# First state space step of a hybrid decoder kernel in another order: B's table ahead of the last u chunk, the taps' product copied out of its bank, scan halves among the conv products

## The chip, the cores and the metric

The kernel runs on all eight cores of one Trainium2 chip, each on its own share of the tokens, without exchange between them. The time is that of the slowest core on the device, in microseconds; the median of several runs is compared. A profile is one execution; its page and rows are of its slowest core, here core 5, unless another is named.

## The reference

One layer of a decoder: root mean square norm, one input projection to B, C, xc and u, a causal depthwise convolution of width 3 on C * xc gated by B, a state space group on u, an output projection, then a SwiGLU block and a last norm. What the change touches is the convolution and the state space group:

```
v     = c_g * xc
conv  = sum(conv_w[k] * v_ext[:, k:k + L] for k in range(3));  conv_out = b_g * conv
h_t   = lam_bar * h_(t-1) + b_bar u_t            (complex, 32 groups of 64 states, 16 inputs each)
y     = Re(c_mat h) + d_skip * u
ssm_out = gelu(y) * sigmoid(gelu(y) @ w_glu + b_glu)
```

Each core has one prompt of 2048 positions and 16 decode sequences of 8, together 2176 columns. The convolution and the state space group each have 512 channels.

## The kernel before

**Tiling.** Activations lie transposed, channels on partitions and 2176 positions along the row, in five chunks of 436 (the last 432 columns; `q` is 0 to 4). The scan works on blocks of 8 positions: in a block the outputs come from a product with taps (`KT`) and from the state at the block's start (`Z`, through `CH`); the states of the 256 blocks come from `e_prompt` (the input product through B's table `BLT`) and a scan over blocks. The 512 channels are four groups (`j` or `i`, 0 to 3), one state space step each.

**Banks.** TensorE writes to eight PSUM banks of 512 float32 columns. In the first part it goes round all eight (`eight`); in the state space part four of them (0 to 3, `four`) serve the projections, tables and outputs in turn, and 4 to 7 hold `e_prompt`'s result. `Banks.turn` makes a product wait for whoever last read the bank that it takes; so the order in which TensorE issues its products also settles for which reader each of them waits.

**Every engine's order is written out by hand**; engines meet only by semaphores, and each works its list strictly in order.

- TensorE (`tensor`): transposes (`tr`) and u chunks (`proj` of 12 to 15, 32 products a chunk); then `b_table(0, eight)` (L344, 32 products of 128 columns, four groups with a bank each), `e_prompt(0)` (L311), `k_table` (L359, the taps' product, 64 products in float32, one bank), and for each `q` a conv chunk `cx(0, q)` (L289, 16 products: xc into one bank, C into the next) followed, up to q = 2, by `b_table(q + 1, four)`. Then for each `i`: `bm(i - 1)` (the gate B, 40 products of L289, waits for the group's second tap, `TPV((j, 0))`), `y_out(i - 1)` (L376, L381), four chunks `cx(i + 1, 0..3)`, `e_prompt(i + 1)`, `cx(i + 1, 4)`.
- ScalarE (`scalar`): `ub` casts a u bank (L515), `mask` casts a bank of B's table to `BLT` (L526), `sines` makes the rotation's sine and cosine with a table load (L546 to L549), `angles` prepares them (L540), `xc` copies an xc bank to SBUF (L557), `halo` and `tap` begin the convolution (L563 to L577), and eight activations read the taps' bank into `KT` (L676).
- VectorE (`vector`): the tables `CLR` and `CLI` (L751); `vx(j, q)` multiplies a C bank by the copied xc (L830); `scan_part(j, hk, part)` for half `hk` of a group has part 0 (two products of 1024 columns out of e_prompt's banks, L865, L868), part 1 (two sums of 512, L871, L873), part 2 (four scans, L880), part 3 (two products of 1024, L885, L886) and part 4 (two sums of 510 columns to `Z`, L896, each followed by one of 2 columns, L899); `turn` and `unturn` (L813, L818) serve the next group's angles; `taps(j, 1)` and `taps(j, 0)` (L849) finish the convolution; `mix` (L839) multiplies it by the gate. Before the first scan, L994 adds the skip term to 64 columns of the taps' bank, in place.
- GpSimd (`gpsimd`): fills `KT` with zeros, loads weight columns in time with TensorE (L1101), and once the last B table is through clears `CH` (L1156) and builds it in four passes from `CLR` and `CLI` (L1163, L1165).

VectorE's list for group 0 is: taps' add; scan half 0, parts 0, 1, 2; `vx(0, 0)`; part 3; `vx(0, 1)`; `turn(1)`; part 4; `unturn(1)`; `vx(0, 2)`, `vx(0, 3)`, `vx(0, 4)`; then scan half 1 with `vx(1, 0)` to `vx(1, 3)` and the two taps between its parts. ScalarE's is: last u casts behind the sines, masks of table 0, zeros and start states in both `Z`, the eight reads of the taps' bank, then the xc copies with the masks between.

Of the kernel before, what the change touches and what calls it, by code (L numbers as in the profile page):

```python
# [80 lines left out]
def program(counts, known):  # L81
# [22 lines left out]
    with ExitStack() as st, nc.allow_non_contiguous_dma(reason="small param layouts"):  # L104
# [21 lines left out]
        ZR = [T("Z%d" % i, 125184 + i * 4352, [128, 2, 4, NC_], BF16) for i in range(2)]  # L126
        IDF = T("IDF", 123904, [128, 2, 128])
        G1B = T("G1B", 125184, [128, D])
        BDR = T("BDR", 67584, [128, 16, 32])
        NBDI = T("NBDI", 61472 + 2048, [128, 16, 32])  # L130
        COS = [T("COS%d" % i, 133888 + i * 8192, [128, 4, NCP]) for i in range(2)]
# [109 lines left out]
        w16 = lambda t: t[:, :].rearrange("p (a h) -> p a h", h=16)  # L241
        c4 = lambda o: h16(o).unsqueeze(2).to_broadcast([128, 16, 9, 16])
        l4 = lambda t: t[:, :, :].unsqueeze(3).to_broadcast([128, 16, 9, 16])
        kv = lambda b: PSUM[:, b, :].rearrange("p (j s h) -> p j s h", j=4, s=8)
        idf, idg = IDF[:, 0, :], IDF[:, 1, :]
        caf = [t[:, :, :].rearrange("p s c -> p (s c)") for t in CA]
        flat = lambda v: v[:, :, :].rearrange("p s c -> p (s c)")
# [6 lines left out]
        def tensor(e):  # L254
# [93 lines left out]

            def k_table():
                b = next(four)  # L350
                for w in BK.turn(b, "kt", KTA, "last"):
                    e.wait_ge(*w)
                e.wait_ge(*PP("nbd1"))
                e.wait_ge(*PV("cli"))
                for j in range(4):
                    for k in range(4):
                        pr = 4 * j + k
                        for lt, rt, last in ((BDR, CLR, 0), (NBDI, CLI, 1)):
                            mm = e.matmul(PSUM[32 * k:32 * k + 32, b, j * 128:(j + 1) * 128], lhsT=lt[:, pr, :],  # L359
                                          rhs=rt[:, pr, 0:8, :].rearrange("p s h -> p (s h)"), start=(last == 0),  # L360
                                          stop=(last == 1), tile_position=(0, 32 * k), skip_group_check=True)
                mm.then_inc(KTM.sem, KTM.up("kt"))
# [75 lines left out]
            for q, ts in enumerate((range(5), range(5, 8), range(8, 12), range(12, 17), ())):  # L438
                for t in ts:
                    tr(0, t)  # L440
                xt_ready(0, q)
                for j in range(4):
                    proj(eight, 12 + j, q, ub_sig(j), (j, q))
            b_table(0, eight)
            e_prompt(0)
            k_table()
            for q in range(5):
                cx(0, q)
                if q < 3:
                    b_table(q + 1, four)  # L450
            for i in range(4):
                if i:
                    bm(i - 1)
# [30 lines left out]
        def scalar(e):  # L484
# [172 lines left out]
            for t in range(12, 17):  # L657
                xts(0, t)
            ubs(3)
            sines(0)  # L660
            ubs(4)
            masks(0)
            e.wait_ge(*XNV((0, 16)))
            e.wait_ge(*LDH0(0))
            z_const(0)
            z_h0(0)
            z_const(1)
            z_h0(1)
            b = BK.of["kt"]
            e.wait_ge(*KTV("kt"))  # L670
            e.wait_ge(*PP("kt0"))
            for k in range(4):
                pq = slice(32 * k, 32 * k + 32)
                for e_ in range(2):
                    cs = slice(32 * k + 16 * e_, 32 * k + 16 * e_ + 16)
                    e.activation(out=KT[pq, :, :, cs], in_=kv(b)[pq], func=AF.Copy, scale=M_[e_][pq]).then_inc(  # L676
                        KTA.sem, KTA.up("last" if (k, e_) == (3, 1) else (k, e_)))
            for q in range(5):
                xc(0, q)
                if q == 0:  # L680
                    angles(1)
                if q < 3:
                    masks(q + 1)
            e.wait_ge(*LDCC(0))
            halo(0)
            for i in range(4):
                if i:
                    xc(i, 4)
                    halo(i)
                if 0 < i < 3:  # L690
                    angles(i + 1)
                if i == 3:
                    tap(3)
                if i:
                    gelu(i - 1)
                if i < 3:
                    tap(i)
                if i < 3:
                    xc(i + 1, 0)
                    xc(i + 1, 1)  # L700
                    if i:
                        z_h0(i + 1)
                    sines(i + 1)
                    xc(i + 1, 2)
                    xc(i + 1, 3)
# [41 lines left out]
        def vector(e):  # L747
# [172 lines left out]
            def act(f, q):  # L920
                lo, hi = CH5[q]
                b = BK.of["gu", f, q, 1]
                if f == 12 and q == 0:
                    for u in range(10, 16):
# [64 lines left out]
            tt(f4(CLR), f4(CLR), f4(CLP), SUB, "clr", "clp")  # L989
            tt(f4(CLP), c4(O_CI), l4(L9R), MUL, "clq", "clr")  # L990
            tt(f4(CLI), f4(CLI), f4(CLP), ADD, "cli", "clq")
            b = BK.of["kt"]
            e.wait_ge(*KTM("kt"))
            e.tensor_tensor(out=kv(b)[:, :, 0, :], in0=kv(b)[:, :, 0, :],  # L994
                            in1=pt_(O_DREP, 64).rearrange("p (j h) -> p j h", j=4), op=ADD).then_inc(
                KTV.sem, KTV.up("kt"))
            scan_part(0, 0, 0)
            scan_part(0, 0, 1)
            scan_part(0, 0, 2)
            vx(0, 0)  # L1000
            scan_part(0, 0, 3)
            vx(0, 1)
            turn(1)
            scan_part(0, 0, 4)
            unturn(1)
            vx(0, 2)
            vx(0, 3)
            vx(0, 4)
            for i in range(4):
                if i:  # L1010
                    first_half(i)
                scan_part(i, 1, 0)
                scan_part(i, 1, 1)
                if i < 3:
# [349 lines left out]
```

## Time and profile before

| what | us |
|---|---|
| median of 3 runs | 812.81 |
| the profiled execution's own time | 812.36 |
| its span on core 5, the slowest | 810.8 |
| spans of cores 0 to 7 | 809.8, 809.5, 810.0, 807.6, 806.9, 810.8, 809.3, 807.5 |

Times in rows are in us from the start of the core's span. In the rows of a timeline a line is a run of like instructions: start, length of the run, engine, line of the kernel, operation, tile written and tiles read, shape, how many, and in brackets how long the engine idled before it and whose end released it. Matmuls are pipelined, so that a run's length reaches some 0.15 us into the next run.

### The profile page before, as it was taken

Reading aid. Unit: us, or ns where it says so; the run is one execution under the profiler, and the core shown is the slowest. Engines: PE = TensorE matmul, PEld = TensorE weight load, DVE = VectorE, ACT = ScalarE, POOL = GpSimd, SP = SyncE. Lnnn points to the kernel's source line nnn. Section 1 sums busy time; section 2 is a strip of 40 time slices with the busy share of each in tenths; the row PEclk is TensorE's granted clock in tenths of the full one; section 3 lists DMA queues with packets and bytes.
Section 4 is the critical chain, followed back from the end, with each engine's and each line's share of the span. In section 5 each row is a group of like instructions: output and inputs, shape, how many; then the busy total and the mean of one; then the engine's idle time right before and its main releaser. Section 6 shows DMA issues by size and latency. Waiting matters only on the chain.

```text
span 810.8 us, 13091 instructions; the slowest of 8 cores (806.9 to 810.8 us)
## 1 busy us (share of the span) xinstructions
PE 756.8 (93%) x4876; PEld 394.5 (49%) x4876; DVE 370.5 (46%) x542; ACT 256.2 (32%) x488; POOL 63.0 (8%) x97
## 2 busy tenths in 40 slices
PE   1678798999799999999999999999999999999996
PEld 1345554555354555555555555555555444444442
DVE  4779669999955888212222222211222122323332
ACT  6686652544246445111111111111111121111111
POOL 3004060001100001010010100100100000000000
PEclk9998999999899999999999999999999999999999
DMA  8921112024435885423242242332420323322221
GB/s 215 324 59 22 32 14 41 15 40 65 94 75 212 272 255 161 84 51 68 39 70 49 40 78 40 52 66 40 72 46 1 101 104 108 104 104 104 103 97 60
DMA packets 24397, 72.51 MB, mean 89 GB/s; under 512 B 2832, under 2 KB 3856, under 8 KB 24336
## 3 DMA queue, kind: packets, MB, share of 16 engines
q0 software_dynamic: 10368, 24.12, 17.9%
q1 hardware_dynamic: 13680, 47.34, 17.3%
q8 instruction: 41, 0.67, 0.3%
q10 hardware_dynamic: 288, 0.21, 0.1%
q14 instruction: 20, 0.16, 0.1%
HBM read 77.60 MB, written 18.17 MB: 118 GB/s over the span
## 4 chain that ended last, share of the span: by engine, by line
PE 87%; DVE 4%; issue 3%; ACT 2%; DMA 2%; SPq 0%; DVEq 0%; ACTq 0%
PE PSUM L420 40%; PE PSUM L434 20%; PE PSUM L289 13%; PE PSUM L405 7%; DMA XR<-x 2%; PE PSUM L376 2%; PE PSUM L394 2%; PE PSUM L269 1%; PE PSUM L381 1%; DVE S L880 1%; PE PSUM L311 1%; ACT XT L503 1%; ACT JNK L486 1%; DVE XN L793 0%; ACT KT L676 0%
## 5 line engine op out<-in xcount | busy, mean ns | idle before, releaser
L420 PE MATMUL PSUM<-XT,WGU 128*128 128x436 bf16 (+1 forms) x1760 | 324.0, 347 | 0.0
L420 PEld LDWEIGHTS PSUM<-XT,WGU 128*128 128x128 bf16 x1760 | 171.9, 98 | 151.0
L928 DVE TENSOR_TENSOR ACT<-PSUM,SIL 128x436 bf16<-128x436 f32 (+1 forms) x110 | 67.2, 611 | 252.8 <-PE PSUM L420 252.3
L434 PE MATMUL PSUM<-WD,ACT 128*128 128x512 bf16 x748 | 161.6, 379 | 1.0 <-DVE ACT L928 1.0
L732 ACT ACTIVATE SIL<-PSUM 128x436 f32<-128x436 f32 (+1 forms) x110 | 58.7, 534 | 258.9 <-PE PSUM L420 258.8
L289 PE MATMUL PSUM<-XT,WIN 128*128 128x436 bf16 (+1 forms) x640 | 128.4, 362 | 7.0 <-DVE XT L807 2.7
L434 PEld LDWEIGHTS PSUM<-WD,ACT 128*128 128x128 bf16 x748 | 73.1, 98 | 89.5 <-issue 1.4
L289 PEld LDWEIGHTS PSUM<-XT,WIN 128*128 128x128 bf16 x640 | 63.7, 101 | 68.3 <-issue 19.9
L1088 DVE TENSOR_TENSOR X1R<-PSUM,X1R 128x512 f32<-128x512 f32 x34 | 23.5, 692 | 84.5 <-PE PSUM L434 84.5
L486 ACT ACTIVATE JNK<-X1R 128x1024 bf16<-128x1024 f32 x17 | 18.0, 1058 | 138.4 <-DVE X1R L1088 138.4
L405 PE MATMUL PSUM<-WOUT,MIX 128*128 128x512 bf16 x272 | 61.0, 379 | 0.0
L269 PE MATMUL PSUM<-IDB,XN 128*128 128x128 bf16 x272 | 22.0, 235 | 28.6 <-DVE XN L793 27.0
L405 PEld LDWEIGHTS PSUM<-WOUT,MIX 128*128 128x128 bf16 x272 | 26.1, 98 | 28.9
L1107 POOL DMA_DIRECT2D WGU<-wgu x22 | 11.6, 529 | 356.0 <-PE PSUM L420 255.0
L269 PEld LDWEIGHTS PSUM<-IDB,XN 128*128 128x128 bf16 x272 | 18.8, 105 | 34.1 <-issue 29.9
L1066 DVE TENSOR_TENSOR X<-PSUM,X 128x512 f32<-128x512 f32 x34 | 23.4, 687 | 12.1 <-PE PSUM L405 12.1
L486 ACT ACTIVATE XN<-X 128x1024 bf16<-128x1024 f32 x17 | 18.0, 1058 | 32.6 <-DVE X L1066 30.8
L376 PE MATMUL PSUM<-UB,KT 128*128 128x272 bf16 x144 | 22.9, 287 | 3.7 <-DVE ZPO L899 3.2
L783 DVE RECIPROCAL RS<-RS 128x1 f32<-128x1 f32 (+1 forms) x43 | 6.9, 159 | 36.8 <-ACT RS L491 36.8
L503 ACT CAST XT<-PSUM 128x512 bf16<-128x512 f32 x43 | 23.0, 589 | 2.0 <-PE PSUM L269 2.0
L1093 DVE SCALAR_TENSOR_TENSOR YO<-X1R,RS,G3B 128x1024 f32<-128x1024 f32 x17 | 21.8, 1284 | 2.7 <-DVE RS L783 2.4
L799 DVE SCALAR_TENSOR_TENSOR XN<-X,RS,G2B 128x1024 bf16<-128x1024 f32 x17 | 21.8, 1284 | 1.8
(131 smaller groups left out, 519.3 us busy)
## 6 DMA issues: line engine op xcount, KB each, us to landing
WGU<-wgu POOLq DMA_DIRECT2D x22, 512.0 KB, 5.1
XR<-x SPq DMA_DIRECT2D x17, 512.0 KB, 16.6
X<-x SPq DMA_DIRECT2D x17, 512.0 KB, 6.6
x_s<-X SPq DMA_DIRECT2D x17, 512.0 KB, 4.2
X1R<-x_s SPq DMA_DIRECT2D x17, 512.0 KB, 3.9
y<-YO SPq DMA_DIRECT2D x17, 512.0 KB, 2.9
WD<-wd POOLq DMA_DIRECT2D x22, 256.0 KB, 6.0
WIN<-win POOLq DMA_DIRECT2D x16, 256.0 KB, 5.4
```

The source lines that it names most:

```text
L269: mm = e.matmul(PSUM[:, b, kk * 128:(kk + 1) * 128], lhsT=XN[i][:, k * 128:(k + 1) * 128], rhs=IDB[:, :], start=True, stop=True)
L289: mm = e.matmul(PSUM[:, b, 0:hi - lo], lhsT=WIN[i][:, k, :], rhs=XT[:, k, lo:hi], start=(k == 0), stop=(k == 7))
L376: e.matmul(PSUM[:, b, 0:NC_], lhsT=KT[:, j, tau, :], rhs=UB[j][:, (s - tau) * NC_:(s - tau + 1) * NC_], start=(tau == 0), stop=False, skip ...
L405: mm = e.matmul(PSUM[:, b, :], lhsT=MIX[k][:, t * 128:(t + 1) * 128], rhs=WOUT[k][:, half * 512:(half + 1) * 512], start=(k == 0), stop=(k ...
L420: mm = e.matmul(PSUM[:, b, 0:hi - lo], lhsT=WGU[f % 3][:, gi, k, :], rhs=XT[:, k, lo:hi], start=(k == 0), stop=(k == 7))
L434: mm = e.matmul(PSUM[:, b, :], lhsT=ACT_[f][:, t * 128:(t + 1) * 128], rhs=WD[f][:, half * 512:(half + 1) * 512], start=(f == 0), stop=(f ...
L486: e.activation(out=junk, in_=x, func=AF.Square, accum_out=SS[ci][:, t:t + 1]).then_inc(SQ.sem, SQ.up((ci, t)))
L503: e.copy(out=XT[:, hh * 4:hh * 4 + 4, t * 128:(t + 1) * 128], in_=PSUM[:, b, :].rearrange("p (k c) -> p k c", k=4)).then_inc(XTA.sem, XTA. ...
L732: e.activation(out=SIL[n % 2][:, 0:hi - lo], in_=PSUM[:, b, 0:hi - lo], func=AF.Silu).then_inc(SLA.sem, SLA.up((f, q)))
L928: e.tensor_tensor(out=ACT_[f][:, lo:hi], in0=PSUM[:, b, 0:hi - lo], in1=SIL[(5 * f + q) % 2][:, 0:hi - lo], op=MUL).then_inc(ACV.sem, ACV. ...
L1066: e.tensor_tensor(out=xs, in0=PSUM[:, b, :], in1=xs, op=ADD).then_inc(X1V.sem, X1V.up((t, half)))
L1088: e.tensor_tensor(out=xs, in0=PSUM[:, b, :], in1=xs, op=ADD).then_inc(Y1V.sem, Y1V.up((t, half)))
```

## The change

TensorE issues B's table 0 ahead of the last u chunk's products, and the conv chunk 0 ahead of the taps' product; B's tables 1 to 3 follow the conv chunks 1 to 3, each one chunk later. The taps' bank is no longer changed in place: VectorE writes the sum of 64 columns to a tile `KTS` in SBUF and copies the other 448 there, which frees the bank; ScalarE's eight activations read `KTS`, two at a time behind each conv chunk's xc copy and masks. `KTS` lies in the room of the second `Z`, so that `z_const(1)` and `z_h0(1)` come after the last of the eight. ScalarE takes the masks of table 0 ahead of the sines. VectorE begins with `vx(0, 0)`, does the taps' sum and copy behind part 1, and does the second scan half of group 0 between `vx(0, 2)` and `vx(1, 0)`; the two taps follow `vx(1, 1)` and `vx(1, 2)`. The later groups keep their order.

```diff
+        KTS = T("KTS", 129536, [128, 512])
...
-                for w in BK.turn(b, "kt", KTA, "last"):
+                for w in BK.turn(b, "kt", KTV, "kt"):
...
                 xt_ready(0, q)
+                if q == 4:
+                    b_table(0, eight)
                 for j in range(4):
                     proj(eight, 12 + j, q, ub_sig(j), (j, q))
-            b_table(0, eight)
             e_prompt(0)
+            cx(0, 0)
             k_table()
-            for q in range(5):
+            for q in range(1, 5):
                 cx(0, q)
-                if q < 3:
-                    b_table(q + 1, four)
+                if q < 4:
+                    b_table(q, four)
...
             ubs(3)
+            masks(0)
             sines(0)
             ubs(4)
-            masks(0)
             e.wait_ge(*XNV((0, 16)))
             e.wait_ge(*LDH0(0))
             z_const(0)
             z_h0(0)
-            z_const(1)
-            z_h0(1)
+            xc(0, 0)
+            angles(1)
+            def kt(k):
...
+                    e.activation(out=KT[pq, :, :, cs], in_=kv(KTS[:, :])[pq], func=AF.Copy,
+                                 scale=M_[e_][pq]).then_inc(
...
+            e.wait_ge(*KTV("kt"))
+            e.wait_ge(*PP("kt0"))
+            for q in range(1, 5):
                 xc(0, q)
-                if q == 0:
-                    angles(1)
-                if q < 3:
-                    masks(q + 1)
+                if q < 4:
+                    masks(q)
+                kt(q - 1)
+            e.wait_ge(*KTA("last"))
+            z_const(1)
+            z_h0(1)
             e.wait_ge(*LDCC(0))
+            xc(1, 0)
             halo(0)
...
                 if i < 3:
-                    xc(i + 1, 0)
+                    if i:
+                        xc(i + 1, 0)
                     xc(i + 1, 1)
...
+            vx(0, 0)
+            scan_part(0, 0, 0)
+            scan_part(0, 0, 1)
             b = BK.of["kt"]
             e.wait_ge(*KTM("kt"))
-            e.tensor_tensor(out=kv(b)[:, :, 0, :], in0=kv(b)[:, :, 0, :],
+            kp, ks = kv(PSUM[:, b, :]), kv(KTS[:, :])
+            e.tensor_tensor(out=ks[:, :, 0, :], in0=kp[:, :, 0, :],
                             in1=pt_(O_DREP, 64).rearrange("p (j h) -> p j h", j=4), op=ADD).then_inc(
-                KTV.sem, KTV.up("kt"))
-            scan_part(0, 0, 0)
-            scan_part(0, 0, 1)
+                KTV.sem, KTV.up("kt0"))
+            e.tensor_copy(out=ks[:, :, 1:8, :], in_=kp[:, :, 1:8, :]).then_inc(KTV.sem, KTV.up("kt"))
             scan_part(0, 0, 2)
-            vx(0, 0)
+            vx(0, 1)
             scan_part(0, 0, 3)
-            vx(0, 1)
             turn(1)
             scan_part(0, 0, 4)
             unturn(1)
             vx(0, 2)
+            scan_part(0, 1, 0)
+            scan_part(0, 1, 1)
             vx(0, 3)
+            scan_part(0, 1, 2)
+            scan_part(0, 1, 3)
             vx(0, 4)
-            for i in range(4):
-                if i:
-                    first_half(i)
+            scan_part(0, 1, 4)
+            vx(1, 0)
+            vx(1, 1)
+            taps(0, 1)
+            vx(1, 2)
+            taps(0, 0)
+            vx(1, 3)
+            for i in range(1, 4):
+                first_half(i)
                 scan_part(i, 1, 0)
```

## Rows read from the trace of the kernel before

**Rows 1.** The page's busy time by engine, core 5 (us, share of the span, instructions)

```profile
PE 756.8 (93%) x4876; PEld 394.5 (49%) x4876; DVE 370.5 (46%) x542; ACT 256.2 (32%) x488; POOL 63.0 (8%) x97
```

**Rows 2.** Busy time of each engine by stretch, core 5, with granted clock

```profile
core 5: us, PE busy (x) PEld busy (x) DVE busy (x) ACT busy (x) POOL busy (x), PEclk, DMA share, GB/s
...
128.00:137.00 9.00, 6.67 (x29) 2.99 (x27) 7.71 (x10) 2.56 (x8) 0.74 (x2) 0.81 0.42 59
137.00:210.00 73.00, 72.49 (x661) 38.46 (x660) 70.87 (x100) 35.21 (x60) 7.40 (x14) 1.00 0.28 43
```

**Rows 3.** TensorE's timeline, core 5, 78 to 141 us

```profile
78.81 1.95 PE L344 MATMUL PSUM<-IDH,TB 128*128 128x128 bf16 x32
82.47 1.93 PE L311 MATMUL PSUM<-UB,BLT 32*128 32x256 bf16 x64 [1.70 <-ACT BLT L526]
...
86.28 3.12 PE L289 MATMUL PSUM<-XT,WIN 128*128 128x436 bf16 x16
...
92.08 1.16 PE L344 MATMUL PSUM<-IDH,TB 128*128 128x128 bf16 x16 [2.23 <-ACT KT L676]
...
94.83 4.12 PE L289 MATMUL PSUM<-XT,WIN 128*128 128x436 bf16 x16 [0.16 <-ACT BLT L526]
...
100.57 3.11 PE L289 MATMUL PSUM<-XT,WIN 128*128 128x436 bf16 x16
103.51 1.95 PE L344 MATMUL PSUM<-IDH,TB 128*128 128x128 bf16 x32
105.30 13.40 PE L289 MATMUL PSUM<-XT,WIN 128*128 128x436 bf16 x72
...
131.12 9.14 PE L289 MATMUL PSUM<-XT,WIN 128*128 128x436 bf16 x40 [2.33 <-DVE CA L849]
```

**Rows 4.** TensorE's timeline, core 0, the first gate product

```profile
131.04 7.51 PE L289 MATMUL PSUM<-XT,WIN 128*128 128x436 bf16 x40 [2.33 <-DVE CA L849]
```

**Rows 5.** ScalarE's timeline, core 5, 73 to 92 us

```profile
73.65 1.06 ACT L546 ACTIVATE COS<-SIN 128x1024 f32<-128x1024 f32 x1
...
78.08 1.76 ACT L515 CAST UB<-PSUM 128x432 bf16<-128x432 f32 x4
79.72 2.08 ACT L526 CAST BLT<-PSUM 128x512 bf16<-128x512 f32 x4
...
86.85 5.08 ACT L676 ACTIVATE KT<-PSUM,PARA 32x512 bf16<-32x512 f32 x8 [4.46 <-DVE PSUM L994]
```

**Rows 6.** VectorE's timeline, core 5, 86 to 131 us

```profile
86.47 0.23 DVE L994 TENSOR_TENSOR PSUM<-PSUM,PART 128x64 f32<-128x64 f32 x1 [2.58 <-PE PSUM L359]
86.71 1.23 DVE L865 TENSOR_TENSOR S<-PSUM,COS 128x1024 f32<-128x1024 f32 x1
...
90.57 2.44 DVE L880 TENSOR_TENSOR_SCAN S<-RR,S 128x256 f32<-128x256 f32 x4
92.92 0.58 DVE L830 TENSOR_TENSOR VX<-PSUM,XC 128x436 f32<-128x436 f32 x1
...
99.65 0.69 DVE L813 TENSOR_SCALAR COS<-SIN 128x1024 f32<-128x1024 f32 x1
...
101.59 1.22 DVE L818 TENSOR_TENSOR SIN<-SIN,COS 128x1024 f32<-128x1024 f32 x1
...
113.16 1.21 DVE L868 TENSOR_TENSOR S<-PSUM,SIN 128x1024 f32<-128x1024 f32 x1
114.48 1.69 DVE L871 TENSOR_TENSOR S<-S,S 128x512 f32<-128x512 f32 x1
116.09 2.38 DVE L873 TENSOR_TENSOR S<-S,S 128x512 f32<-128x512 f32 x1
...
128.28 2.48 DVE L849 SCALAR_TENSOR_TENSOR CA<-VX,PARA,CA 128x2176 f32<-128x2176 f32 x1
```

**Rows 7.** GpSimd's timeline, core 5, the building of CH

```profile
105.59 3.51 POOL L1156 MEMSET CH<- 128x4096 f32 x1 [25.54 <-PE PSUM L344]
...
113.73 1.89 POOL L1163 CAST CH<-CLR 64x2048 bf16<-64x2048 f32 x1 [0.51 <-POOL CH L1165]
115.78 2.15 POOL L1165 TENSOR_SCALAR CH<-CLI 64x2048 bf16<-64x2048 f32 x1 [0.16 <-POOL CH L1163]
```

**Rows 8.** Span and mean granted clock by core

```profile
core 0: 809.8 us, clock 0.987
```

More of the change, by code:

```diff
@@ L243, in program @@
         l4 = lambda t: t[:, :, :].unsqueeze(3).to_broadcast([128, 16, 9, 16])
-        kv = lambda b: PSUM[:, b, :].rearrange("p (j s h) -> p j s h", j=4, s=8)
+        kv = lambda t: t.rearrange("p (j s h) -> p j s h", j=4, s=8)
         idf, idg = IDF[:, 0, :], IDF[:, 1, :]
@@ L666, in scalar @@
             z_h0(0)
-            z_const(1)
-            z_h0(1)
[L669 to L672, printed above, removed]
+            xc(0, 0)
+            angles(1)
+            def kt(k):
                 pq = slice(32 * k, 32 * k + 32)
@@ L675, in scalar @@
                     cs = slice(32 * k + 16 * e_, 32 * k + 16 * e_ + 16)
-                    e.activation(out=KT[pq, :, :, cs], in_=kv(b)[pq], func=AF.Copy, scale=M_[e_][pq]).then_inc(
+                    e.activation(out=KT[pq, :, :, cs], in_=kv(KTS[:, :])[pq], func=AF.Copy,
+                                 scale=M_[e_][pq]).then_inc(
                         KTA.sem, KTA.up("last" if (k, e_) == (3, 1) else (k, e_)))
-            for q in range(5):
+            e.wait_ge(*KTV("kt"))
+            e.wait_ge(*PP("kt0"))
+            for q in range(1, 5):
                 xc(0, q)
-                if q == 0:
-                    angles(1)
-                if q < 3:
-                    masks(q + 1)
+                if q < 4:
[4 more added lines that the diff above has]
+            z_h0(1)
             e.wait_ge(*LDCC(0))
+            xc(1, 0)
             halo(0)
```

## The prediction

> **What bounds the kernel now.** I read the share of busy time first: TensorE is busy 93% of core 5's span, every other engine under half [rows 1]. So only TensorE's idle time and its slow clock can be won back, and the diff touches only the first state space step, some 73 to 140 us. The stretches say how much lies there [rows 2]: from 137 to 210 us TensorE is busy 72.5 of 73 us at full clock, while from 128 to 137 us it idles 2.3 us and its mean granted clock is 0.81, a mix of its two levels, 1.2 and 2.4 GHz. TensorE's timeline places the idle time by the brackets [rows 3]: 1.70 us before the input product of the scan (L311; ScalarE's casts of B's table are late), 2.23 us before the second B table (L344; its bank is the taps' product, held until ScalarE has read it eight times), 0.16 us behind that at 94.83, and 2.33 us before the first gate product (L289, `bm(0)`, at 131.12), which waits for VectorE's second tap. That is 6.4 us. The clock adds two terms: 16 products at 94.83 take 4.12 us where the same 16 at 100.57 take 3.11 [rows 3], and the 40 of `bm(0)` take 9.14 on core 5 and 7.51 on core 0 [rows 3, 4]. All that can be had is thus 6.4 + 1.0 + 1.6 = 9.0 us, and a few waits of under half a us: some 10 us, 1.2%. The order of VectorE's work sets how much comes.
>
> I lay the new order over core 5's timeline. A start on TensorE follows the end it waits for by about 0.15 us. 16 products of a conv chunk (`cx`) take 2.95 us start to start, a B table 1.8, `e_prompt` 1.85, the taps' product 1.95 [rows 3].
>
> **B's table ahead of the last u chunk.** The table started at 78.81 behind that chunk's 32 products (5.9 us), so it now starts near 73.0; both end at 80.8 as before. ScalarE has finished the previous chunk at 73.65, where the sines began [rows 5]. It now does first the four mask casts (2.08 us in their row, 1.9 from start to next start, to 75.55), then the sines with their table load (73.65 to 78.08 before, 4.43 us, now to 80.0), then the last u casts, 0.41 apart. `e_prompt` needs the second of these, done at 80.9, for its bank, and starts at 81.05 instead of 82.47: 1.4 us earlier. The four weight loads of GpSimd that wait for the last u chunk start about 2 us later; the first is needed at 108, so this costs nothing.
>
> **Chunk 0 ahead of the taps' product, and the copy.** `e_prompt` to 82.9, `cx(0,0)` to 85.85, taps' product to 87.8, `cx(0,1)` to 90.75. VectorE, its tables done, waits for `cx(0,0)` and does `vx(0,0)` from 86.1 to 86.7. Its first two scan parts take 3.75 us (86.71 to 90.57 with a short wait, [rows 6]), to 90.4. Then the taps are added and copied. The add of 64 columns is the old one (0.23). A copy of 448 columns out of a bank is in no row; the nearest is the product of 436 columns out of a bank, 0.58 us, and I take 0.6. Below, it can't be under the 0.23 of the 64 columns; above, I allow the 1.23 of 1024 columns; the next scan part would then be 0.6 us later. So the bank is free at 91.05, and the wait of 2.23 us for ScalarE's eight reads goes. What is late next is the ring of four banks. The second B table now turns over the banks of `cx(0,0)`, the taps, and `cx(0,1)`; its fourth group waits for `vx(0,1)`, which stands behind the four scans (2.35 us): 93.95, on TensorE 94.1. The third group ended near 92.5, so this new wait is 1.6 us. `cx(0,2)` runs 94.55 to 97.5.
> VectorE then does part 3 (two products of 1.15 us), `turn` and part 4 (99.65 to 101.59 before, 1.9 us) and `unturn` (1.15) [rows 6], and only then `vx(0,2)`, done at 99.85. The third B table's last group waits for it: a second new wait of 1.0 us. `cx(0,3)` runs from 100.45 to 103.4, the last table follows without a wait, since `vx(0,3)` is ready at 104.3 and needed at 104.75, `cx(0,4)` ends at 108.1, and `cx(1,0)` starts there. Before, it started 5.9 us behind 105.30, at 111.2. The gain at that point is 3.1 us.
> ScalarE's new order hides: after `angles(1)` it waits for the copy to 91.2. Queued behind that wait is `xc(0,1)`, done at 91.7, which costs TensorE's third group 0.2 us (in the 1.6 above, as the fourth waits anyway). The eight reads of the taps, 5.08 us in one piece before [rows 5], go two at a time behind the masks, 1.25 us each, into idle time; the last end at 108.8, and their reader, `y_out(0)`, starts past 133. If their cover were gone the whole price would be those 5.08 us. That they now read SBUF and no bank is in no row; at half as much again they still end by 111.
>
> **The second scan half among the conv products.** Before, VectorE was at its second product at 113.16, and the last tap (2.48 us) began at 128.28, behind which `bm(0)` could start [rows 6]. Now it begins at 99.75, and its scans and part 3 are done at 109.0, `vx(0,4)` at 109.5. Here GpSimd comes in. Its building of CH waits for the last B table, which ends at 105.3, 0.15 us earlier than before: a memset of 3.5 us to 108.9 and four passes of 1.9 us to about 118 [rows 7]. Two sums of 512 columns on VectorE that ran beside those passes took 1.69 and 2.38 us; each ended 0.5 us behind the end of a pass, while the product of 1024 columns out of a bank at 113.16 kept its 1.21 us, as in the 1.23 of 86.71 [rows 6, 7]. Undisturbed such a sum is 0.6 us, by half that product. In the new order these passes meet part 4 (109.45) and the taps. I take: the first sum waits for the first pass (111.0) and ends at 111.6; the second pass goes to 113.5 and holds the next short operation; the second sum slips in, to 114.2; the third pass holds the last short one to 116.15. So `vx(1,0)` ends at 116.75 instead of 111.9. TensorE needs it at 115.5, in the middle of `cx(1,2)`, and waits 1.4 us. The first tap waits for the fourth pass (118.1), and the second is done at 123.5.
> The Trainium skill, page "SBUF — State Buffer", section "Who interferes with whom", says that a VectorE instruction with two SBUF inputs is shut out by a GpSimd instruction that reads SBUF, for that instruction's whole length, and not by one that only writes. The stretched rows agree; no row here has a tap beside such a pass, and if the taps were exempt they would end some 0.8 us earlier, which changes nothing on TensorE.
>
> **The sum.** `bm(0)` starts at 114.0 + 2.95 + 1.4 + 2.95 + 1.85 + 2.95 = 126.1 instead of 131.12: 5.0 us. Its 2.33 us wait for the tap is gone, the tap being ready 2.6 us before. With no long wait just ahead I take it at full clock, another 1.6 us: 6.6 on core 5. From there both engines hold their old distance (VectorE reaches the next second half some 7 us after `y_out(0)` starts, as before), so it carries to the end. On core 0 `bm(0)` was at full clock already [rows 4], and its span is 809.8 [rows 8]; it gains 5.0 and perhaps 0.5 of VectorE's lag behind it. So the slowest core falls from 810.8 to about 804.4: 6.4 us. The profiled execution took 812.36 us, 1.56 more than its span; so 806.0, and with the median of the runs shown 0.45 above that execution, 806.4.
>
> **The rivals.**
> (a) Less contention: part 4 gets through before the passes or between them, `vx(1,0)` is ready at 111.9, and TensorE doesn't wait at 115.5. `bm(0)` starts at 124.7, and the gain is 1.4 us more, 8.0 on core 5: 805.0. For it: part 4 comes only 0.5 us behind the start of the first pass. Against: 0.5 us is late all the same.
> (b) More contention and no clock: every one of part 4's four operations waits out a pass. `vx(1,0)` ends at 118.8, the wait is 3.4 us, `bm(0)` starts at 128.1, and after such a wait its clock is low as before. The gain is 3.0 us: 809.8. For it: of the two stretched sums the second also waited out a pass though its engine was ready at 116.09, 0.3 us behind the pass's start in the row [rows 6, 7]. The same section of the Trainium skill ("SBUF — State Buffer", "Who interferes with whom") has whoever issues first hold the port to its end, which allows strict turns. Against: the passes wait for one another, and the 128x2 operation fits in a gap between two.
> (c) Slower: TensorE's clock. The new waits of 1.6 and 1.0 us lie close together at 92.5 and 99, among small products. If the clock falls at the first and stays at 1.2 GHz through `cx(0,2)`, the third table and `cx(0,3)`, this adds 2.95 + 1.8 + 2.95 less the 1.0 us hidden in the wait, 6.7; with `bm(0)` slow as well (1.6), 8.3 us are given back of 6.4: 1.9 slower, 814.7. It decides from 6.4 us of work done at half clock beyond what I assume. For it: behind the 2.23 us of waiting the clock did fall at 94. Against: it was back by 100.57, and the 1.70 us before 82.47 left the 16 products at 86.28 at full speed, 3.12 us [rows 3].
> (d) The change doesn't do what it says: the ring's new waits replace the old one whole. They sum to 2.6 us against 2.4 between 89 and 95, so that part is nearly null already in my sum; the gain must come from `e_prompt` (1.4), the clock, and the tap. It is inside the forecast's own range.
>
> **How the numbers follow.** Forecast 0.50, (a) 0.20, (b) 0.26, (c) 0.04; (d) is no case of its own. The predicted time is 806.4. The range takes (a), with 0.8 us under it for the lag on other cores, and (b) with 0.6 above: 804.2 to 810.4. Faster by over 2% (16 us, about what a measurement of this kernel can tell from no change) is out of reach, as 10 is all there is: 0.01. Slower by over 2% would need 20 us of half clock in (c): 0.01. Within: 0.98.
>
> **What would show it.** In the new trace: `e_prompt` about 1.4 us earlier; no wait of L344 for KT, instead waits for VX of about 1.6 and 1.0 us; Z sums at 109 to 114 stretched beside CH's passes; a wait for VX before 117; `bm(0)` starting near 126 with no wait for CA and taking 7.5 us; from `y_out(0)` on, the old pattern shifted by 6.6. I am wrong if `bm(0)` still waits for CA, if cores show half clock after 95, or if the shift shrinks after 150.

## The result, and the profile after

The changed kernel takes 807.42 us (median of 4 runs, 807.13 to 807.62), the kernel before 812.65 in the same call (median of 4): a ratio of 0.9935, 95% interval 0.9922 to 0.9948, so 5.2 us less. Against 2% that is no difference; the forecast was 806.4, inside a range of 804.2 to 810.4.

The changed kernel's profiled execution took 807.62 us. The spans of its cores lie between 800.7 and 806.1; core 0 is now the slowest, and core 5, the slowest before, has 805.1 (the page and the rows below are core 0's unless another is named):

```profile
core 0: 806.1 us, clock 0.988
...
core 5: 805.1 us, clock 0.989
```

The busy time by engine on its page, to be set against [rows 1]:

```profile
PE 752.6 (93%) x4853; PEld 393.5 (49%) x4876; DVE 373.4 (46%) x543; ACT 256.2 (32%) x488; POOL 63.0 (8%) x97
```

The stretches, for [rows 2]:

```profile
core 0: us, PE busy (x) PEld busy (x) DVE busy (x) ACT busy (x) POOL busy (x), PEclk, DMA share, GB/s
...
91.00:100.00 9.00, 7.14 (x77) 5.00 (x74) 9.00 (x17) 5.27 (x11) 0.00 (x0) 1.00 0.01 3
100.00:128.00 28.00, 26.48 (x225) 15.46 (x226) 26.67 (x27) 17.36 (x31) 13.48 (x9) 1.00 0.16 24
128.00:137.00 9.00, 9.00 (x77) 4.38 (x76) 7.95 (x13) 4.37 (x13) 0.53 (x1) 1.00 0.44 64
...
210.00:222.00 12.00, 8.69 (x129) 3.61 (x119) 10.85 (x22) 2.28 (x6) 0.00 (x0) 0.58 0.27 91
```

Two things are to be seen. From 91 to 137 us TensorE runs at its upper level, 2.4 GHz, throughout; VectorE has not a moment free from 91 to 100, so the new order has made it the engine that paces that part. And the last line, which lies far behind the change, shows a granted clock of 0.58, where the kernel before has 0.72 in the 12 us that lie around the same work (core 0, 214.3 to 226.3): there something was given back.

TensorE's timeline, for [rows 3] and [rows 4]:

```profile
81.76 1.93 PE L312 MATMUL PSUM<-UB,BLT 32*128 32x256 bf16 x64 [0.41 <-ACT UB L518]
...
94.85 0.61 PE L345 MATMUL PSUM<-IDH,TB 128*128 128x128 bf16 x8 [1.52 <-DVE VX L838]
...
100.75 0.61 PE L345 MATMUL PSUM<-IDH,TB 128*128 128x128 bf16 x8 [1.01 <-DVE VX L838]
...
117.15 4.58 PE L290 MATMUL PSUM<-XT,WIN 128*128 128x436 bf16 x24 [0.78 <-DVE VX L838]
...
123.52 10.45 PE L290 MATMUL PSUM<-XT,WIN 128*128 128x432 bf16 x56
```

The brackets say what became of the old waits: 1.70 before `e_prompt` is now 0.41; 2.23 for `KT` is replaced by 1.52 and 1.01 for `vx` (the ring of four banks: a table's product takes a bank that `vx` has to read first); 0.78 is new, for `vx(1, 0)`; and the 2.33 for the tap is gone, since the last row runs from `cx(1, 4)` (16 products) straight into `bm(0)` (40).

VectorE beside GpSimd's passes, in the place of the stretched sums of [rows 6] and the passes of [rows 7]:

```profile
91.24 0.61 DVE L1009 COPY KTS<-PSUM 128x448 f32<-128x448 f32 x1
...
110.33 2.02 DVE L904 TENSOR_TENSOR Z<-S,S 128x510 bf16<-128x510 f32 x1
112.27 1.84 DVE L907 TENSOR_TENSOR ZPO<-S,S 128x2 f32<-128x2 f32 x1
114.03 0.68 DVE L904 TENSOR_TENSOR Z<-S,S 128x510 bf16<-128x510 f32 x1
114.63 1.85 DVE L907 TENSOR_TENSOR ZPO<-S,S 128x2 f32<-128x2 f32 x1
116.40 1.12 DVE L838 TENSOR_TENSOR VX<-PSUM,XC 128x436 f32<-128x436 f32 x2
117.44 3.35 DVE L857 SCALAR_TENSOR_TENSOR CA<-VX,PARA,CA 128x2176 f32<-128x2176 f32 x1
```

```profile
109.91 1.88 POOL L1183 CAST CH<-CLR 64x2048 bf16<-64x2048 f32 x1 [0.19 <-POOL CH L1176]
111.96 2.13 POOL L1185 TENSOR_SCALAR CH<-CLI 64x2048 bf16<-64x2048 f32 x1 [0.17 <-POOL CH L1183]
114.57 1.89 POOL L1183 CAST CH<-CLR 64x2048 bf16<-64x2048 f32 x1 [0.48 <-POOL CH L1185]
116.62 1.90 POOL L1185 TENSOR_SCALAR CH<-CLI 64x2048 bf16<-64x2048 f32 x1 [0.16 <-POOL CH L1183]
```

A sum of two columns takes 1.84 and 1.85 us: no work of that size does (it takes 0.15 alone), it waits out a pass. Both end with one, at 114.11 and 116.48, where passes end at 114.09 and 116.46. The first sum of 510 columns and the tap, 0.68 and 2.47 us long alone, end about that much behind a pass's end (112.35 behind 111.79, 120.79 behind 118.52).

**Where the time went.** The cores start the stretch at different times, by when their loads of x are done: the last transposes ahead of the last u chunk begin at 59.7 to 65.1 us, another core being late in each execution. So I measure from those transposes on each core and take the mean over all eight cores of one profiled execution. `ep` is the start of `e_prompt(0)`, `y0` and `y3` those of `y_out(0)` and `y_out(3)`, glu the first product with `w_glu`, which follows the last gate product `bm(3)`. The rows with names like "half back" are the experiments below. All in us:

| kernel | to ep | ep to y0 | y0 to y3 | y3 to glu | glu to end | whole |
|---|---|---|---|---|---|---|
| before | 18.45 | 57.01 | 79.67 | 16.69 | 574.63 | 746.45 |
| changed | 17.06 | 52.05 | 79.97 | 17.58 | 574.59 | 741.25 |
| table back | 18.26 | 52.05 | 79.97 | 17.15 | 574.59 | 742.01 |
| bank read | 16.95 | 55.34 | 79.62 | 17.17 | 574.55 | 743.62 |
| half back | 17.08 | 57.12 | 80.00 | 17.04 | 574.57 | 745.81 |
| passes late | 17.08 | 51.13 | 79.98 | 16.68 | 574.56 | 739.44 |
| fills | 16.96 | 51.11 | 79.97 | 16.63 | 574.56 | 739.23 |
| ring | 16.89 | 55.05 | 79.98 | 17.11 | 574.57 | 743.60 |
| ring, passes late | 16.86 | 49.50 | 79.97 | 17.28 | 574.57 | 738.17 |
| before, fills | 18.30 | 53.50 | 79.70 | 16.86 | 574.57 | 742.92 |
| filled wait | 17.09 | 52.05 | 79.97 | 16.45 | 574.55 | 740.12 |
| ring, passes late, filled | 16.91 | 49.51 | 79.98 | 16.84 | 574.60 | 737.84 |

The first two lines give the account: -1.39 (B's table), -4.96 (up to `y_out(0)`), +0.30 and +0.89 behind it and -0.04 to the end, together -5.20, which is what the medians show (5.23). The change wins 6.35 us where it was made and loses 1.2 where it touches nothing.

### The profile page after: what moved, and what is told of

It reads as the page before. It is cut to its first block, busy times and chain, and to the rows that moved or that the text cites. A ratio compares the mean times of both kernels' runs of the same rounds, so it can differ in the third digit from the quotient of the medians.

```text
span 806.1 us, 13070 instructions; the slowest of 8 cores (800.7 to 806.1 us)
## 1 busy us (share of the span) xinstructions
PE 752.6 (93%) x4853; PEld 393.5 (49%) x4876; DVE 373.4 (46%) x543; ACT 256.2 (32%) x488; POOL 63.0 (8%) x97
## 4 chain that ended last, share of the span: by engine, by line
PE 88%; DVE 4%; issue 3%; DMA 2%; ACT 2%; SPq 1%; DVEq 0%; ACTq 0%
PE PSUM L421 40%; PE PSUM L435 20%; PE PSUM L290 13%; PE PSUM L406 7%; DMA XR<-x 2%; PE PSUM L377 2%; PE PSUM L395 2%; PE PSUM L270 1%; PE PSUM L382 1%; PE PSUM L312 1%; DVE S L888 1%; ACT XT L506 1%; ACT JNK L489 1%; PE PSUM L345 1%; DVE XN L801 0%
## 5 line engine op out<-in xcount | busy, mean ns | idle before, releaser
L290 PE MATMUL PSUM<-XT,WIN 128*128 128x436 bf16 (+1 forms) x640 | 125.0, 356 | 4.8 <-DVE XT L815 2.7
```

The source lines that it names most:

```text
L290: mm = e.matmul(PSUM[:, b, 0:hi - lo], lhsT=WIN[i][:, k, :], rhs=XT[:, k, lo:hi], start=(k == 0), stop=(k == 7))
```

## The experiments

Every expectation was on record before its kernel ran. Each ratio is to the kernel before in the same call, with its 95% interval. Experiments 1 to 4 had a before of 812.51 us, 5 to 8 of 813.05, and 9 to 11 of 812.83.

**1. B's table back behind the last u chunk.** The changed kernel, with

```diff
                 xt_ready(0, q)
-                if q == 4:
-                    b_table(0, eight)
...
+            b_table(0, eight)
             e_prompt(0)
```

and ScalarE's masks of table 0 behind the sines again.

> The changed kernel with B's table 0 behind the last u chunk again, and its masks behind the last u casts. Theory (sum of steps): e_prompt waits some 1.7 us again instead of 0.4, everything behind it is 1.4 us later, since VectorE's unbroken stretch starts behind cx(0,0): 808.8 against 807.4. Rival (the u chunk's order is hidden by later waits for VectorE): the new waits of 1.5 and 1.0 us in front of the B tables shrink, and the time stays within 0.3 us of 807.4.

Measured: 808.49 us, 0.9948 (0.9931 to 0.9964). TensorE's timeline has the wait of [rows 3] back:

```profile
79.61 1.93 PE L312 MATMUL PSUM<-UB,BLT 32*128 32x256 bf16 x64 [1.69 <-ACT BLT L528]
```

In the table `e_prompt` is 1.20 us later and nothing up to `y_out(3)` changes. So this part is worth 1.2 us at its place and 1.1 in the medians, a little under the 1.4 forecast.

**2. ScalarE reads the bank again, no copy.** The order stays; the sum of 64 columns is in place and the eight reads come in one piece.

```diff
-                for w in BK.turn(b, "kt", KTV, "kt"):
+                for w in BK.turn(b, "kt", KTA, "last"):
...
-                    e.activation(out=KT[pq, :, :, cs], in_=kv(KTS[:, :])[pq], func=AF.Copy,
+                    e.activation(out=KT[pq, :, :, cs], in_=kv(PSUM[:, BK.of["kt"], :])[pq], func=AF.Copy,
...
-            e.tensor_copy(out=ks[:, :, 1:8, :], in_=kp[:, :, 1:8, :]).then_inc(KTV.sem, KTV.up("kt"))
```

> The changed kernel without the copy: the skip term is added in the bank, and ScalarE reads the bank eight times in one piece ahead of xc(0,1). Theory: the eight reads take 5.1 us, from 91.4 to 96.5 on core 0; xc(0,1) and so vx(0,1) come behind them, VectorE idles some 3 us in front of vx(0,1), and all behind is 2.9 us later: 810.3. Rival (the ring's new waits replaced the old one whole): no more than 0.5 us later than 807.4.

Measured: 809.41 us, 0.9967 (0.9957 to 0.9978). TensorE's timeline, core 5:

```profile
93.25 2.31 PE L345 MATMUL PSUM<-IDH,TB 128*128 128x128 bf16 x24 [4.51 <-ACT KT L676]
95.34 4.11 PE L290 MATMUL PSUM<-XT,WIN 128*128 128x436 bf16 x16
```

The wait for `KT` is 4.51 us, the ring's two waits are not there, and behind it the clock falls: 16 products take 4.11 us where the changed kernel's take 3.11. `y_out(0)` comes 3.3 us later. The copy of 0.61 us, with the spreading of the eight reads that it allows, is thus worth 3.3 at its place: about 2.0 of waiting (4.51 less 1.52 and 1.01) and the rest by the clock. In the medians it is 2.0, less than the 2.9 expected: in the table 0.35 and 0.41 come back in the two stretches behind `y0`.

**3. The second scan half back behind the conv chunks.** VectorE's list of group 0 alone:

```diff
             vx(0, 2)
-            scan_part(0, 1, 0)
-            scan_part(0, 1, 1)
             vx(0, 3)
-            scan_part(0, 1, 2)
-            scan_part(0, 1, 3)
             vx(0, 4)
-            scan_part(0, 1, 4)
+            scan_part(0, 1, 0)
+            scan_part(0, 1, 1)
             vx(1, 0)
+            scan_part(0, 1, 2)
             vx(1, 1)
+            scan_part(0, 1, 3)
             taps(0, 1)
             vx(1, 2)
+            scan_part(0, 1, 4)
             taps(0, 0)
```

> The changed kernel with the second scan half of group 0 where it stood before, between vx(1,0) and the taps. Theory: bm(0) waits for the tap again, some 2.5 us, and starts 1.8 us later than in the changed kernel; where its clock is low behind that wait, 1.6 us more: 809.2 to 810.8. Rival (the tap was late only because the whole stretch was): the tap is ready in time, no wait, 807.4 or up to 0.8 less, as TensorE's wait of 0.78 us for vx(1,0) goes.

Measured: 812.0 us, 0.9991 (0.998 to 1.0002), above the 809.2 to 810.8 expected: with this part undone the median shows no gain any more, and the mean over the cores only 0.6 us. VectorE and TensorE, core 5:

```profile
113.69 5.25 DVE L888 TENSOR_TENSOR_SCAN S<-RR,S 128x256 f32<-128x256 f32 x4
```

```profile
119.59 1.63 PE L290 MATMUL PSUM<-XT,WIN 128*128 128x436 bf16 x8 [2.02 <-DVE VX L838]
...
128.73 9.20 PE L290 MATMUL PSUM<-XT,WIN 128*128 128x436 bf16 x40 [2.33 <-DVE CA L857]
```

The four scans take 5.25 us beside the passes (2.42 elsewhere), which the expectation had not counted. TensorE waits 2.02 us for the `vx(1, 1)` queued behind them and 2.33 for the tap, as before, and `bm(0)` runs at low clock. That is so on five cores; on cores 0 to 2 the clock falls already behind the 2.02 (8 products take 3.0 us instead of 1.63), and the wait for the tap is 0.99. So the 3 us that TensorE has won by some 105 us are worth nothing while VectorE's list ends the stretch; from `ep` to `y0` it is 57.12, the old 57.01.

**4. GpSimd's passes held until the second scan half is done.** One wait ahead of the four passes:

```diff
             e.wait_ge(*PV("cli"))
+            e.wait_ge(*LV(("p1", 0, 1)))
             for e_ in range(2):
```

> The changed kernel with GpSimd's four passes over CH held until part 4 of the second half is done. Theory (each VectorE operation with two operands in SBUF waits out a GpSimd pass): Z's sums fall to 0.69 and the short ones to 0.15 us, TensorE's wait of 0.78 us for VX goes, each tap now waits out up to 1.9 us of a pass but ends ahead of bm(0): 0.8 us less, 806.6. Rival (they are slowed by something else, such as ScalarE's halo and tap, which run at the same time): Z's sums stay at 2 us and the time at 807.4.

**5. Fills in place of the passes.**

```diff
-                e.tensor_copy(out=CH[ps, :, :, 0, cs], in_=CLR[ps, :, 1:9, :]).then_inc(CHP.sem, CHP.up((0, e_)))
+                e.memset(CH[ps, :, :, 0, cs], 0.0).then_inc(CHP.sem, CHP.up((0, e_)))
...
-                e.tensor_scalar(out=CH[ps, :, :, 1, cs], in0=CLI[ps, :, 1:9, :], scalar1=-1.0, scalar2=1.0, op0=MUL,
-                                op1=MUL).then_inc(CHP.sem, CHP.up("last" if e_ else (1, e_)))
+                e.memset(CH[ps, :, :, 1, cs], 0.0).then_inc(CHP.sem, CHP.up("last" if e_ else (1, e_)))
```

> The changed kernel with GpSimd's four passes over CH replaced by four fills of the same places with zeros; this leaves out the states' part of y. Theory (only a GpSimd operation that reads SBUF holds VectorE's second operand): the fills run beside part 4 and the taps without stretching them (0.69, 0.15 and 2.48 us), TensorE's wait of 0.78 us goes: 806.6. Rival (any GpSimd operation does): Z's sums and the short ones are stretched to the fills' ends, and the time stays at 807.4.

Measured: 805.69 us for experiment 4 (0.9922, 0.9903 to 0.9941) and 805.59 us for 5 (0.9911, 0.9894 to 0.9929), 0.9 and 1.0 below what was expected. Both take the 0.78 us of TensorE's wait away, and `y_out(0)` comes 0.92 and 0.94 us earlier. That is half of what they win. The other half is 0.90 and 0.95 us behind `y_out(3)`, where neither changes anything: it is the 0.89 that the changed kernel loses there, and no expectation had it. With the passes held back part 4's sums take 0.68 and 0.15 us, so ScalarE's work at that time, the rival, was not what stretched them. The fills, with which the kernel leaves out the states' part of `y`, show the mechanism best. VectorE and GpSimd with fills:

```profile
108.54 0.68 DVE L904 TENSOR_TENSOR Z<-S,S 128x510 bf16<-128x510 f32 x1
109.14 0.15 DVE L907 TENSOR_TENSOR ZPO<-S,S 128x2 f32<-128x2 f32 x1
...
113.81 2.47 DVE L857 SCALAR_TENSOR_TENSOR CA<-VX,PARA,CA 128x2176 f32<-128x2176 f32 x1
```

```profile
108.11 1.80 POOL L1183 MEMSET CH<- 64x2048 bf16 x1 [0.18 <-POOL CH L1176]
110.03 1.80 POOL L1185 MEMSET CH<- 64x2048 bf16 x1
```

GpSimd is about as busy as with passes (1.80 us each for 1.89, the last fill from 114.22 to 116.02, beside the tap), and the same operations beside it take 0.68, 0.15 and 2.47 us instead of 2.02, 1.84 and 3.35. What GpSimd reads is what stretches VectorE; that it writes is not. This is the rule of the Trainium skill, page "SBUF — State Buffer", section "Who interferes with whom", and the trace now agrees for the tap too, of which no row stood ahead of the prediction.

**6. Each `vx` ahead of the scan part that delayed it.** This goes at the ring's waits:

```diff
-            scan_part(0, 0, 2)
             vx(0, 1)
+            scan_part(0, 0, 2)
             scan_part(0, 0, 3)
+            vx(0, 2)
             turn(1)
...
-            vx(0, 2)
             scan_part(0, 1, 0)
-            scan_part(0, 1, 1)
             vx(0, 3)
+            scan_part(0, 1, 1)
```

with `xc(0, 1)` ahead of ScalarE's wait for the copy.

> The changed kernel with vx(0,1) ahead of the four scans, vx(0,2) ahead of turn, vx(0,3) between part 0 and part 1 of the second half, and xc(0,1) ahead of ScalarE's wait for the copy. Theory (VectorE, busy without a break from 87 to 126 us, sets the pace): the waits of 1.5 and 1.0 us in front of the B tables go, but TensorE gives them back in front of vx(1,0), whose wait grows from 0.8 to 2.5 us or more: 0.5 us less, 806.9. Rival (TensorE sets the pace): bm(0) starts 2.5 us earlier, 804.9.

Measured: 810.77 us, 0.9976 (0.9964 to 0.9988), 3.3 us slower than the changed kernel where it was to be faster. TensorE, core 0 and then core 4:

```profile
93.72 0.61 PE L345 MATMUL PSUM<-IDH,TB 128*128 128x128 bf16 x8 [0.19 <-DVE VX L840]
...
114.45 4.58 PE L290 MATMUL PSUM<-XT,WIN 128*128 128x436 bf16 x24 [3.34 <-DVE VX L840]
```

```profile
116.51 7.52 PE L290 MATMUL PSUM<-XT,WIN 128*128 128x436 bf16 x24 [3.34 <-DVE VX L840]
```

The wait of 1.52 fell to 0.19 as meant; the second, of 1.01, stayed at 0.97. But the tables end earlier, and the passes with them: the first begins 43.15 us behind the core's own start (104.02 less 60.87) instead of 45.25 (109.91 less 64.66). So they meet part 3 as well as part 4. VectorE, core 0:

```profile
104.42 2.91 DVE L896 TENSOR_TENSOR S<-S,SIN 128x1024 f32<-128x1024 f32 x1
...
107.78 1.85 DVE L906 TENSOR_TENSOR Z<-S,S 128x510 bf16<-128x510 f32 x1
109.55 0.15 DVE L909 TENSOR_TENSOR ZPO<-S,S 128x2 f32<-128x2 f32 x1
109.62 2.39 DVE L906 TENSOR_TENSOR Z<-S,S 128x510 bf16<-128x510 f32 x1
111.93 1.84 DVE L909 TENSOR_TENSOR ZPO<-S,S 128x2 f32<-128x2 f32 x1
```

Four of the five operations shown that read SBUF twice are stretched, and TensorE waits 3.34 us for the `vx(1, 0)` behind them. This is the prediction's rival (b), which put the wait at 3.4 and the time at 809.8. On cores 2, 4, 5 and 6 the clock falls too: the granted clock from 100 to 128 us is 0.88 there, and 24 products take 7.3 to 7.5 us instead of 4.58, the same wait of 3.34 standing before both. That is 2.7 to 2.9 us more on four of eight cores.

**7. The same with the passes held back**, that is 6 with the wait of 4.

> Both: the order of e6 and GpSimd's passes held until part 4 of the second half is done. Theory: with part 4 unstretched vx(1,0) is in time, and both gains come: bm(0) starts 2.8 us earlier than in the changed kernel, 804.6. Rival (the passes now hold both taps, and bm(0) waits for the second): bm(0) waits over 1 us for CA, and the time is 806 or more.

Measured: 805.14 us, 0.9902 (0.9885 to 0.9919). `y_out(0)` comes 49.50 us behind `e_prompt`, 2.55 earlier than in the changed kernel, and TensorE has no wait from 102.87 us to `y_out(0)`. So the new order is worth 1.6 us (51.13 to 49.50) once the passes are out of its way, and with them it cost 3.0 (52.05 to 55.05). It is now the taps and the passes that meet, off TensorE's path, and each stretches the other. VectorE, then GpSimd:

```profile
113.09 3.60 DVE L859 SCALAR_TENSOR_TENSOR CA<-VX,PARA,CA 128x2176 f32<-128x2176 f32 x1
...
117.13 3.59 DVE L859 SCALAR_TENSOR_TENSOR CA<-VX,PARA,CA 128x2176 f32<-128x2176 f32 x1
```

```profile
114.54 3.89 POOL L1186 CAST CH<-CLR 64x2048 bf16<-64x2048 f32 x1
118.59 3.88 POOL L1188 TENSOR_SCALAR CH<-CLI 64x2048 bf16<-64x2048 f32 x1 [0.16 <-POOL CH L1186]
```

**8. Fills in the kernel before.** The edit of 5 on the old kernel, to see how much of the tap's lateness was the passes.

> The kernel before with the four passes replaced by four fills; this leaves out the states' part of y. Theory (the passes stretched the two sums by 2.7 us, and the tap's lateness of 2.33 us is that): the sums take 0.69 us, bm(0) waits under 0.3 us and keeps its clock on every core: 2.3 us less on some cores and 3.9 on others, 809.7. Rival (the tap is late for the order alone): the wait stays over 1.5 us and the time within 1 us of the kernel before.

Measured: 808.58 us, 0.9947 (0.9928 to 0.9966), about 1 us short of what the whole change brings, and 1.1 below the 809.7 expected. The tap is done in time, but for 0.47; TensorE, core 5:

```profile
126.45 7.51 PE L289 MATMUL PSUM<-XT,WIN 128*128 128x436 bf16 x40 [0.47 <-DVE CA L849]
```

So the passes cost 3.5 us between `ep` and `y0` in the old order (57.01 less 53.50), the clock of `bm(0)` included, where they cost the changed kernel 0.94. Of the 4.96 us that the change wins there, about half (2.6) is the scan half taken out of their way; the other 2.4 (53.50 to 51.11) are won without any pass.

**9. Products in the wait before `y_out(3)`.** Eight products of 436 columns into a bank that nothing reads, to see whether the 0.89 us lost behind `y_out(3)` are the clock:

```diff
+                if fill:
+                    b = next(ring)
...
+                    for n in range(fill):
+                        e.matmul(PSUM[:, b, 0:436], lhsT=WIN[SLOT[3]][:, n % 8, :], rhs=XT[:, n % 8, 0:436],
+                                 start=True, stop=True)
...
-            y_out(3, four)
+            y_out(3, four, 8)
```

> The changed kernel with eight idle products of 436 columns (into a free bank, never read) between e_sample and y_out(3), where TensorE waits 3.3 us for the last Z. Theory (what the profiled execution lost behind y_out(3), 0.7 us more from its start to w_glu's first product on seven of eight cores, is TensorE's low clock): the clock is back earlier, and from y_out(3)'s start to w_glu's first product it is 16.5 us or less on every core instead of 17.7; the time falls by 1 us, to 806.4. Rival (it is another wait): the distance stays at 17.7 us and the time at 807.4.

Measured: 806.66 us, 0.9933 (0.9917 to 0.995); the stretch behind `y_out(3)` takes 16.45 us instead of 17.58, and is the same on all cores. TensorE in the changed kernel, core 0, then core 5, the one core without the loss, and then the kernel before on core 5:

```profile
213.77 0.39 PE L377 MATMUL PSUM<-UB,KT 128*128 128x272 bf16 x1 [3.31 <-DVE ZPO L907]
...
218.19 0.64 PE L382 MATMUL PSUM<-Z,CH 128*32 128x272 bf16 x8
```

```profile
218.01 0.41 PE L382 MATMUL PSUM<-Z,CH 128*32 128x272 bf16 x8
```

```profile
222.54 0.64 PE L381 MATMUL PSUM<-Z,CH 128*32 128x272 bf16 x8
223.70 0.42 PE L381 MATMUL PSUM<-Z,CH 128*32 128x272 bf16 x8
```

and core 0 with the eight products:

```profile
205.10 3.07 PE L373 MATMUL PSUM<-XT,WIN 128*128 128x436 bf16 x8
208.80 0.28 PE L385 MATMUL PSUM<-UB,KT 128*128 128x272 bf16 x1 [0.64 <-DVE ZPO L915]
...
212.44 0.41 PE L390 MATMUL PSUM<-Z,CH 128*32 128x272 bf16 x8
...
217.93 7.51 PE L290 MATMUL PSUM<-XT,WIN 128*128 128x436 bf16 x40 [1.28 <-DVE CA L865]
```

Eight small products take 0.64 us at 1.2 GHz and 0.41 at 2.4. The changed kernel works 3.4 us of `y_out(3)` at the lower level on core 5 and some 6 on the other seven, the kernel before 3 to 5; with products in the wait none. 1.13 us come back there, more than the 0.89 lost. What is late next is the tap of the last group (1.28), so no more is to be had from the clock alone. The median moves by only 0.76 us; the profiled execution's whole, by 1.13.

**10 and 11. All of it together**: 7 with the eight products of 9, and a third form with four more products at three places of `e_sample`.

> e7 (new VectorE order and held GpSimd passes) with the eight idle products ahead of y_out(3). Theory: as in f1, 0.5 to 1 us under e7: 804.4. Rival: no difference to e7, 805.1.

> f2 with four more idle products ahead of each of e_sample's last three groups, whose 256 small products leave TensorE mostly idle. Theory (the clock falls in e_sample already, so that it must be held up there): the granted clock stays at 1.00 from 200 to 226 us, y_out(3) to w_glu takes 15.3 us, and the time is 803.5; y_out(3) starts no later, as it waits for VectorE. Rival (e_sample's products are late then, or the clock falls all the same): 804.4 or more.

Measured: 803.83 us, 0.99 (0.9883 to 0.9916), and 804.0 us, 0.9898 (0.9878 to 0.9917). The first is the fastest kernel of this study, 3.6 us below the changed one. The second has a granted clock of 1.00 from 200 to 226 us on six cores, where the tap's wait of 1.25 stands behind `y_out(3)` all the same, and 0.93 on two, where `y_out(3)` starts 0.8 to 0.9 us later. By the medians it isn't faster, against the 803.5 expected.

## Why the prediction was right, and which step missed

The rows below are core 0's; it began 0.84 us later than the core 5 over which the forecast was laid (64.66 against 63.82), and this is taken off where the two are compared.

- **B's table ahead:** right. `e_prompt` 1.4 us earlier was forecast, 1.39 measured, and by experiment 1 this part's own share is 1.2.
- **The copy and the ring:** right in each term. The copy took 0.61 us for 0.6, the waits of the second and third B table 1.52 and 1.01 for 1.6 and 1.0, and `cx(1, 0)` started at 108.0 (105.92 + 2.95 - 0.84) for 108.1. The cover that was named held as well: the eight reads take 1.33 us for two (1.25 forecast), and the last end over 23 us before their reader starts.
- **The clock at the new waits:** right that it holds; the granted clock is 1.00 from 91 to 128 us, so rival (c) fell. Experiment 6 shows that the rival was worth naming: behind a wait of 3.34 us the clock fell on four cores.
- **Part 4 beside the passes:** right in its pattern, operation by operation (first sum and the short one stretched, second sum through, the last short one stretched), and too dear by about half a us: `vx(1, 0)` ends at 116.2 for 116.75, TensorE waits 0.78 for 1.4. Rival (a) wanted no contention and put it at 1.4 us; experiments 4 and 5 give 0.9 there. Rival (b) wanted every operation stretched, and is what experiment 6 runs into when the passes start 2.1 us earlier.
- **`bm(0)`:** no wait for the tap, started at 125.6 for 126.1, at full clock. Measured from each core's own start, `y_out(0)` comes 6.8 us earlier on core 5 (76.27 to 69.48) and 5.5 on core 0 (74.64 to 69.14), for 6.6 and 5.5.
- **"So it carries to the end": this step missed**, by 1.2 us, which is more than the 1.0 between 806.4 and 807.42. The shift of 6.35 us shrinks to 5.2 behind `y_out(0)`, one of the prediction's own signs of being wrong ("if the shift shrinks after 150"). The prediction had looked at the distance of the two engines and neither at VectorE's list item by item nor at TensorE's clock behind 210 us, which no group of rows ahead of the prediction shows. The two losses are of different kinds. 0.30 us comes with a gap on VectorE ahead of the `Z` sums of the last group's second half, 0.46 in the changed kernel and 0.11 before (in the rows below 214.97 + 1.22 = 216.19, and the sum starts at 216.30), which delays `y_out(3)` on every core. 0.89 is the clock in `y_out(3)`, shown by the rows and the result of experiment 9. Core 0 loses both, and its gain at `y_out(0)` was the smaller one: from its own start it has 746.05 to 741.44 us, 4.6 less, where core 5, which keeps the clock, has 6.5 less. That core 0 is now the slowest comes from its start as well, the latest of the eight.
- **The last term was luck in part.** The slowest core was to fall from 810.8 to 804.4 us and stands at 806.1, 1.7 off; 0.84 of this is the later start of the core, which no change of the order sets. The forecast then added 0.45 us because the median before lay that much above the profiled execution; now it lies 0.2 below its execution (807.42 against 807.62), and so only 1.0 of the 1.7 is left in the time.

VectorE on core 0, the kernel before and then the changed one:

```profile
214.97 1.22 DVE L886 TENSOR_TENSOR S<-S,SIN 128x1024 f32<-128x1024 f32 x1
216.30 0.69 DVE L896 TENSOR_TENSOR Z<-S,S 128x510 bf16<-128x510 f32 x1
```

```profile
211.97 0.69 DVE L904 TENSOR_TENSOR Z<-S,S 128x510 bf16<-128x510 f32 x1 [0.46 <-DVE S L894]
```

The gap of 0.46 is there in every kernel here with the copy in VectorE's list, and not in the three without it (before, before with fills, and the bank read of experiment 2, where `y0` to `y3` is 79.62 as before), whatever else was changed. It goes with the one extra instruction, then; whether and how an instruction some 120 us earlier makes it was not tried and stays open. Why the clock in `y_out(3)` rose later on seven cores than on the eighth, whose wait of 3.45 us lies among theirs (2.47 to 3.58), is open too; so is why it rose as early as in the kernel before in experiments 4 and 5 (16.68 and 16.63 us behind `y_out(3)`), which change nothing there.

The parts' worth: undoing the scan half costs 5.1 us between `ep` and `y0`, undoing the copy 3.3, undoing the table 1.2 ahead of it. Together that is 9.6, more than the 6.35 won. The rows of experiment 3 suggest why: the first two lie on parallel paths, TensorE's and VectorE's list, which meet at `bm(0)`, and the later one sets it. No run undid both.

## What to carry to other kernels

When work is reordered, lay every engine's list in time, also one that the change doesn't touch: here GpSimd's passes started when TensorE let them, and with the order of experiment 6 their start decided between 805 and 811 us. A gain in one engine's waits can be lost by what it sets off earlier, so hold such work back by a wait where its own reader comes late. And follow a forecast gain to the end of the kernel through every place where TensorE idles, since its clock there can take back a us that nothing in the changed code shows.

## What the runs showed of the hardware

- The same wait of TensorE doesn't always have the same price. Before, 2.33 us stood ahead of `bm(0)` on all eight cores, and its 40 products took 9.14 us on core 5 and 7.51 on core 0 [rows 3, 4] (9.1 to 9.2 on four cores, 7.51 on the other four); in experiment 6 a wait of 3.34 was followed by 24 products in 4.58 us on four cores and in 7.3 to 7.5 on the others. In experiment 3 a wait of 2.02 us was followed by a fall of the clock on three cores. Timelines of one core are not enough to price a wait.
- The stretching goes both ways. A pass of GpSimd took 1.89 us alone and 3.89 beside a tap, the tap 2.47 alone and 3.60 beside a pass.
- A fill by GpSimd of 1.80 us stretched nothing on VectorE, where a pass of 1.89 that reads stretched a sum of two columns from 0.15 to 1.84 us.
- Putting products that nothing reads into a wait of 3.3 us made the next stretch 1.13 us shorter.
